# The router of an expert layer: logits placed between the row turns, three rank products, selections and gathering in halves

## The chip, the cores and the metric

The kernel runs on one core of a Trainium2 chip, in one launch. The metric is the device time of one execution in microseconds (us); the figure given for a kernel is the median of its runs.

## The reference

Two layers are computed, each a token mixer and a channel mixer, on 256 tokens of 1024 features. The change lies in the channel mixer of the second layer: each token is sent to its two best of eight experts, and each expert is a SwiGLU with weights of its own.

```python
def moe_swiglu(h, w_router, b_router, w_gate_e, w_up_e, w_down_e):
    t = h.reshape(n, d)                                   # n = 256 tokens, d = 1024
    logits = (t @ w_router).astype(jnp.float32) + b_router.astype(jnp.float32)
    top_val, top_idx = lax.top_k(logits, TOP_K)           # 2 of 8
    gates = jax.nn.softmax(top_val, axis=-1)
    e_flat = top_idx.reshape(-1)
    order = jnp.argsort(e_flat, stable=True)              # 512 pairs, sorted by expert
    ...
    yb = lax.map(expert_block, (xb, blk_e)).reshape(p, d) # swiglu of each expert on its tokens
    y = jnp.zeros((n, d), h.dtype).at[tok_sorted].add(yb[dest] * g_sorted[:, None].astype(h.dtype))
    return y.reshape(bsz, s, d)
```

## The kernel before

The order of work on each engine is written out by hand, one instruction stream for each engine; an instruction waits on semaphores, and whatever stands behind it on its engine waits too. Layer 0, layer 1's mixer, the router and the eight experts follow each other. All matrices are held with 128 partitions; 256 tokens are two blocks (`TB = 2`), 1024 features eight tiles (`KD = 8`). The PE multiplies plain float32 in two records for each product, and values marked float32r in one; where full precision is wanted from float32r, a value is split into a high and a low part, and the products of both are summed.

The router, in the order of the data:

- **Strips and logits.** The normalised activations `hT` (features by tokens) come tile by tile from ACT (`shift`). The PE multiplies each with the router's weights into four strips of one bank (L1282), then turns all of `hT` into token rows in the four banks of `Y` (16 transposes, L1286), then sums the four strips into logits (L1292), from the DVE's copy `s4` of the strips (L2261).
- **Choice.** The DVE adds the bias (L2264), takes the two best (L2268, L2271), makes one-hot rows `oh` (L2278) and their sum `Mm` (L2280, `routed`).
- **Rows in two parts.** ACT first computes an exponential for the gates (waits for the DVE's L2272), then, once `y_full` says that all rows are turned, copies the four banks of `Y` to `htok_hi` (float32r). The DVE subtracts to get `htok_lo` (L2284, four instructions).
- **Ranks.** Five PE products of `Mm` with a triangle and with ones (L1297 to L1301) count, for each token, the earlier tokens of its expert. The DVE reads them (L2287 and on), and works out for each pair its `slot` among 512 pairs sorted by expert.
- **Selections.** `sel` is a matrix of 256 tokens by 512 slots with a 1 where a token has a slot: for each of two blocks a comparison with `iota` (L2305) and a second that is added to it (L2308, `sel_ready`).
- **Gathering.** The PE multiplies `htok_hi` and `htok_lo` with `sel` into eight banks, one for each feature tile (L1312, L1313: 32 products of 512 columns). Banks 0 and 1 are `PG`, 2 to 5 are the four banks of `Y`, 6 and 7 are those of the logits and the ranks. ACT and DVE copy them by turns to `xs` (`xs_ready`).
- **First expert.** The PE waits for all eight copies (L1315) and for the table (L1316), then reads the expert's count and branches to the code written for that size (L638 to L659). The POOL engine waits for the same copies, reads where the expert's rows begin, and copies them to `xe` (L2532). The expert's first product (L1348) needs both.

The weights of the experts (42 MB each) come through one queue on SP into 14 slots; the first 14 transfers need nothing from the router, each later one waits until a slot has been read. `busy(bank, n)` is a helper that issues `n` float32 products of 256 columns whose result nobody reads (L818); the kernel has them already around its norms.

Of the kernel before, what the change touches and what calls it, by code (L numbers as in the profile page):

```python
# [16 lines left out]
F32 = mybir.dt.float32  # L17
# [3 lines left out]
ALU = mybir.AluOpType  # L21
# [3 lines left out]
P = 128  # L25
T, D, L = 256, 1024, 2
TB = T // P
KD = D // P
# [4 lines left out]
FF, NE = 3584, 8  # L33
# [22 lines left out]
PAIRS = 2 * T  # L56
# [231 lines left out]
def build(nc, ap, out, ypairs):  # L288
# [13 lines left out]
    with ExitStack() as ctx:  # L302
# [10 lines left out]
        Y = ps("Y", [P, 4, 512])  # L313
# [13 lines left out]
        hT = sb("hT", [P, KD, T])  # L327
# [11 lines left out]
        ones = sb("ones", [P, P])  # L339
# [37 lines left out]
        first = sb("first", [P, NE], I32)  # L377
# [68 lines left out]
        sel = cut_parts("ffn", TB, PAIRS)  # L446
# [16 lines left out]
        Mm = cut("route", TB, NE)  # L463
# [4 lines left out]
        slot = cut("route", 2 * TB)  # L468
# [7 lines left out]
        htok_hi, htok_lo = (h_parts[:, i, :, :].rearrange("p k t -> p (k t)").rearrange("p (b d) -> p b d", b=TB) for i in range(2))  # L476
# [9 lines left out]
        ident = con[:, C_ID:C_ID + P]  # L486
        tri = con[:, C_TRI:C_TRI + P]
        ident_r, caus_r, chunk_r = (con_parts[:, c:c + P] for c in (C_IDR, C_CAUS, C_MK))
        iota = con[:, C_IOTA:C_IOTA + PAIRS]
# [33 lines left out]
        tr_full = sem("tr_full")  # L523
        tr_free = [sem(f"tr_free{i}") for i in range(2)]
        y_full = sem("y_full")
# [45 lines left out]
        htok_ready = sem("htok_ready")  # L571
        hlo_ready = sem("hlo_ready")
        table_ready = sem("table_ready")
        sel_ready = sem("sel_ready")
        xg_full = sem("xg_full")
        xs_ready = sem("xs_ready")
# [25 lines left out]
        xg_banks = [PG[:, 0, :], PG[:, 1, :], Y[:, 0, :], Y[:, 1, :], Y[:, 2, :], Y[:, 3, :]] + tr  # L602
# [191 lines left out]
        def _(pe):  # L794
            mm = nc.tensor.matmul
# [13 lines left out]
            def take_tr(name):  # L809
                b = TR.bank(name)  # L810
                if TR.before(name):
                    pe.wait_ge(tr_free[b], TR.before(name))
                return tr[b]
# [437 lines left out]
            bank = take_tr("lam")  # L1251
# [25 lines left out]
            bank = take_tr("router")  # L1277
# [3 lines left out]
                g = 32 * (k % 4)  # L1281
                last = mm(bank[g:g + 32, 0:T], wr[:, k, :], hT[:, k, :], start=(k < 4), stop=(k >= 4))  # L1282
            last.then_inc(tr_full, 1)
            for k in range(KD):
                for b in range(TB):
                    last = nc.tensor.transpose(Y[:, 2 * b + k // 4, (k % 4) * P:(k % 4 + 1) * P],  # L1286
                                               hT[:, k, b * P:(b + 1) * P], ident)
            last.then_inc(y_full, 1)
            bank = take_tr("logit")
            pe.wait_ge(*tr_done("router"))  # L1290
            for b in range(TB):
                last = mm(bank[:, b * NE:(b + 1) * NE], s4[:, b * P:(b + 1) * P], strip_sum, start=True, stop=True)  # L1292
            last.then_inc(tr_full, 1)

            bank = take_tr("rank")
            pe.wait_ge(routed, 1)
            mm(bank[:, 0:NE], tri, Mm[:, 0, :], start=True, stop=True)  # L1297
            mm(bank[:, NE:2 * NE], ones[:, :], Mm[:, 0, :], start=True, stop=False)
            mm(bank[:, NE:2 * NE], tri, Mm[:, 1, :], start=False, stop=True)
            mm(bank[:, 2 * NE:3 * NE], ones[:, :], Mm[:, 0, :], start=True, stop=False)  # L1300
            mm(bank[:, 2 * NE:3 * NE], ones[:, :], Mm[:, 1, :], start=False, stop=True).then_inc(tr_full, 1)  # L1301


            pe.wait_ge(htok_ready, 4)
            pe.wait_ge(hlo_ready, 4)
            pe.wait_ge(sel_ready, TB)
            pe.wait_ge(*tr_done("logit"))
            pe.wait_ge(*tr_done("rank"))
            for k in range(KD):
                f = slice(k * P, (k + 1) * P)  # L1310
                for b in range(TB):
                    mm(xg_banks[k], htok_hi[:, b, f], sel[:, b, :], start=(b == 0), stop=False)  # L1312
                    last = mm(xg_banks[k], htok_lo[:, b, f], sel[:, b, :], start=False, stop=(b == TB - 1))  # L1313
                last.then_inc(xg_full, 1)
            pe.wait_ge(xs_ready, KD)  # L1315
            pe.wait_ge(table_ready, 1)  # L1316
            pe.sem_inc(ye_ready, 2)
            def landed_unit(e, *unit):
# [556 lines left out]
        def _(ve):  # L1875
# [3 lines left out]
            def mark(ins):  # L1879
                ins.then_inc(dve_seq, 1)  # L1880
                steps[0] += 1
                return ins

            def settle():

                ve.wait_ge(dve_seq, steps[0])
# [391 lines left out]
                    mark(V.tensor_scalar(oh[:, b, c, :], iota[:, 0:NE], ixf[:, b, c:c + 1], None, ALU.is_equal))  # L2278
            settle()
            V.tensor_tensor(Mm, oh[:, :, 0, :], oh[:, :, 1, :], ALU.add).then_inc(routed, 1)  # L2280
            for q in range(4):
                o = slice((q % 2) * 512, (q % 2 + 1) * 512)
                ve.wait_ge(htok_ready, q + 1)
                V.tensor_tensor(htok_lo[:, q // 2, o], Y[:, q, :], htok_hi[:, q // 2, o].bitcast(F32),  # L2284
                                ALU.subtract).then_inc(hlo_ready, 1)
            bank, free = tr_item("rank")
            mark(V.tensor_copy(total, bank[:, 2 * NE:3 * NE]))  # L2287
            settle()
# [12 lines left out]
            settle()  # L2301
            mark(V.tensor_reduce(slot, ohp.rearrange("p b c e -> p (b c) e"), AX.X, ALU.add))
            settle()
            for b in range(TB):
                mark(V.tensor_scalar(sel[:, b, :], iota, slot[:, 2 * b:2 * b + 1], None, ALU.is_equal))  # L2305
            settle()
            for b in range(TB):
                V.scalar_tensor_tensor(sel[:, b, :], iota, slot[:, 2 * b + 1:2 * b + 2], sel[:, b, :].bitcast(F32),  # L2308
                                       ALU.is_equal, ALU.add).then_inc(sel_ready, 1)
            ve.wait_ge(*tr_done("rank"))  # L2310
            mark(V.tensor_copy(row_of[:, :], slot))
            settle()
# [254 lines left out]
```

## Time and profile before

| | |
|---|---|
| Median of 3 runs (1731.25, 1731.34, 1742.16) | 1731.34 us |
| The profiled execution | 1729.92 us, its span 1728.1 us |
| PE busy | 1510.0 us (87% of the span) |
| DVE, ACT, POOL busy | 731.6, 561.6, 63.2 us |
| HBM read | 482.66 MB, 282 GB/s over the span |
| Chain that ended last | PE 79%, DMA 10%, issue 4%, DVE 3%, ACT 2%, POOL 1% |

The span runs from the first to the last instruction; the device time of the same execution is 1.8 us longer. The router lies between about 686 and 717 us of the span. Times in rows are microseconds from the span's start. "PEclk" is the granted clock of the PE: 1.00 stands for 2.4 GHz, 0.50 for 1.2 GHz. PEld is the PE's loading of weights, a "q" after an engine (PEldq, SPq) its sequencer.

### The profile page before, as it was taken

What the parts mean: (1) busy time and instruction counts of PE and PEld (TensorE: products, weight loads), DVE (VectorE), ACT (ScalarE), POOL (GpSimd) and SP (SyncE); (2) the same over time, 40 slices, a digit from 0 to 9 for tenths busy, and PEclk for the clock granted to TensorE, in tenths of its full rate; (3) what the DMA queues carried; (4) which work ended last, traced back from release to release, by engine and by line L of the source; (5) the groups of instructions that cost most, each with busy time, mean ns of one, the idle gap of its engine ahead of it and who ended that gap; (6) DMA issues with size and microseconds to landing.
All of it is one profiled execution on the core that took longest, in us unless ns stands there. A gap on an engine that the chain in (4) does not pass through costs nothing.

```text
span 1728.1 us, 29764 instructions
## 1 busy us (share of the span) xinstructions
PE 1510.0 (87%) x12028; PEld 1196.6 (69%) x12029; DVE 731.6 (42%) x1054; ACT 561.6 (32%) x777; POOL 63.2 (4%) x66
## 2 busy tenths in 40 slices
PE   5999989999999999665659999989996569999894
PEld 3868768999976776544447875489995458888552
DVE  2263165665534523300017871167661036666212
ACT  2134144444322321100007760055551035554101
POOL 0010000000010001000000000000000000000002
PEclk9999999999999999788878999989998879999898
DMA  9726466545452437499999999996667996555794
GB/s 356 274 99 240 179 244 269 198 176 203 140 190 73 171 146 288 193 424 423 425 424 427 413 389 414 425 391 262 262 250 295 424 423 268 219 219 219 301 426 153
DMA packets 74557, 488.85 MB, mean 283 GB/s; under 512 B 9792, under 2 KB 13920, under 8 KB 16544
## 3 DMA queue, kind: packets, MB, share of 16 engines
q1 hardware_dynamic: 72176, 479.94, 69.3%
q10 hardware_dynamic: 1648, 4.59, 0.7%
q8 instruction: 114, 1.87, 0.4%
q0 software_dynamic: 576, 2.10, 0.4%
q14 instruction: 43, 0.35, 0.1%
HBM read 482.66 MB, written 3.93 MB: 282 GB/s over the span
## 4 chain that ended last, share of the span: by engine, by line
PE 79%; DMA 10%; issue 4%; DVE 3%; ACT 2%; SPq 1%; POOL 1%; ACTq 0%; POOLq 0%; DVEq 0%
PE PG L1348 9%; DMA arena<-in_experts 6%; PE PG L921 6%; PE Y L947 5%; PE PG L1458 5%; PE PG L1392 5%; PE Y L1360 4%; PE TRB L1392 4%; PE Y L1420 4%; PE Y L955 3%; PE PG L923 3%; PE TRB L1398 3%; PE Y L1209 3%; PE PG L1398 3%; PE TRB L865 3%
## 5 line engine op out<-in xcount | busy, mean ns | idle before, releaser
L1348 PE MATMUL PG<-ring,mixT 128*32 128x128 f32 (+1 forms) x1920 | 117.0, 348 | 64.3 <-issue 64.3
L1541 ACT ACTIVATE parts<-ring 128x2048 fp32r<-128x2048 f32 x84 | 157.3, 1901 | 15.1 <-DMA ring<-in_weights 10.8
L2353 DVE COPY arena<-TRB 128x64 f32<-128x64 f32 (+1 forms) x70 | 17.6, 252 | 340.8 <-PE TRB L1334 340.8
L1348 PEld LDWEIGHTS PG<-ring,mixT 128*32 128x32 f32 (+1 forms) x1920 | 90.3, 138 | 94.7 <-issue 79.6
L921 PE MATMUL PG<-h_parts,parts 128*128 128x512 f32 x432 | 152.8, 394 | 1.4 <-DVE arena L2238 1.4
L1541 ACT ACTIVATE rope<-PG 64x128 f32<-64x128 f32 (+2 forms) x84 | 27.2, 324 | 377.9 <-PE PG L1348 353.5
L1348 PE MATMUL PG<-arena,mixT 128*32 128x128 f32 (+1 forms) x1664 | 100.0, 345 | 42.6 <-issue 42.6
L1348 PEld LDWEIGHTS PG<-arena,mixT 128*32 128x32 f32 (+1 forms) x1664 | 76.4, 135 | 70.4 <-issue 56.8
L923 PE MATMUL PG<-h_parts,parts 128*128 128x256 f32 x432 | 121.8, 282 | 0.0
L2223 DVE TENSOR_TENSOR parts<-ring,parts 128x2048 fp32r<-128x2048 f32 x42 | 95.1, 2290 | 39.1 <-ACT parts L1541 38.9
L2337 DVE TENSOR_TENSOR ring_parts<-ring,parts 128x2048 fp32r<-128x2048 f32 x42 | 95.0, 2288 | 20.3 <-PE Y L1411 18.0
L2337 DVE TENSOR_TENSOR parts<-arena,parts 128x2048 fp32r<-128x2048 f32 x42 | 95.3, 2288 | 17.5 <-PE Y L1411 14.9
L921 PEld LDWEIGHTS PG<-h_parts,parts 128*128 128x128 f32 x432 | 81.2, 188 | 19.4 <-DVE arena L2238 1.6
L947 PE MATMUL Y<-hT,ring 128*128 128x256 f32 x416 | 93.4, 385 | 0.0
L947 PEld LDWEIGHTS Y<-hT,ring 128*128 128x128 f32 x416 | 79.4, 193 | 11.6 <-issue 0.8
L923 PEld LDWEIGHTS PG<-h_parts,parts 128*128 128x128 f32 x432 | 81.3, 188 | 0.0
L1541 ACT ACTIVATE parts<-arena 128x2048 fp32r<-128x2048 f32 x42 | 78.9, 1902 | 3.6 <-PE PG L1458 3.6
L889 PE MATMUL Y<-parts 128*128 128x256 f32 x224 | 63.4, 283 | 0.2 <-DVE parts L2247 0.2
L891 PE MATMUL Y<-parts 128*128 128x256 f32 x224 | 63.4, 283 | 0.0
L890 PE MATMUL Y<-parts 128*128 128x256 f32 x224 | 63.4, 283 | 0.0
L1392 PEld LDWEIGHTS PG<-h_parts,scr_parts 128*128 128x128 f32 x224 | 37.3, 198 | 36.4 <-ACT scr_parts L1541 20.5
L1392 PE MATMUL PG<-h_parts,scr_parts 128*128 128x320 f32 (+1 forms) x224 | 45.7, 348 | 19.2 <-ACT scr_parts L1541 19.2
(366 smaller groups left out, 2721.4 us busy)
## 6 DMA issues: line engine op xcount, KB each, us to landing
ring<-in_experts SPq DMA_DIRECT2D x168, 1024.0 KB, 12.6
arena<-in_experts SPq DMA_DIRECT2D x168, 1024.0 KB, 16.3
ring<-in_weights SPq DMA_DIRECT2D x116, 1024.0 KB, 6.6
ring<-in_weights SPq DMA_DIRECT2D x4, 512.0 KB, 4.3
ypairs<-hT ACTq DMA_DIRECT2D x3, 512.0 KB, 6.6
tok<-in_x SPq DMA_DIRECT2D x1, 1024.0 KB, 9.3
result<-scr SPq DMA_DIRECT2D x2, 512.0 KB, 2.6
ring<-in_weights SPq DMA_DIRECT2D x2, 432.0 KB, 6.3
```

Of the source, the lines that this page charges most:

```text
L921: mm(PG[:, m, :].rearrange("p (i t) -> p i t", i=2), w_hi[d % SPLITS][:, c], h_parts[:, :, k, :], start=(k == 0), stop=False, skip_group_c ...
L923: last = mm(PG[:, m, 0:T], w_lo[d % SPLITS][:, c], h_hi[:, k, :], start=False, stop=(k == KD - 1), skip_group_check=True)
L947: last = mm(bank_part, ring[:, s, k, c:c + m], hT[:, k, :], start=(k == 0), stop=(k == KD - 1))
L1348: last = mm(bank[i * n:(i + 1) * n, 0:width], xe[:, k, 0:n], w[k // 4][:, k % 4, i * width:(i + 1) * width], start=(k == 0), stop=(k == KD ...
L1360: last = mm(o, actT[:, s % 2, f, 0:n], w[:, f, c:c + width], start=(s == 0 and f == 0), stop=(s == STAGES - 1 and f == 1))
L1392: last = mm(both, hi[:, k, i // 2, i % 2, :], h_parts[:, :, h * KD // 2 + k, 0:n], start=(h == 0 and k == 0), stop=False, skip_group_check ...
L1398: last = mm(bank[:, 0:n], lo[:, k, i // 2, i % 2, :], h_parts[:, 0, h * KD // 2 + k, 0:n], start=False, stop=(h == 1 and k == KD // 2 - 1) ...
L1420: last = mm(o, a[:, s % 2, f, :], w[:, f, c:c + width], start=(opens and s == 0 and f == 0), stop=(closes and s == STAGES - 1 and f == 1))
L1458: last = mm(bank, x[j][:, h * KD // 2 + k, :], w[:, k, :], start=(opens and k == 0), stop=(closes and k == KD // 2 - 1))
L1541: return nc.scalar.activation(out_, in_, func, **kw)
L2223: V.tensor_tensor(w_lo[d % SPLITS], ring[:, slot_of[slot_of_dense(d)], :, :].rearrange("p k c -> p (k c)"), w_hi[d % SPLITS].bitcast(F32), ...
L2337: V.tensor_tensor(w_lo_e[q % SLOTS_E], ring_e[q % SLOTS_E].rearrange("p k c -> p (k c)"), w_hi_e[q % HI].bitcast(F32), ALU.subtract).then_ ...
```

## The change

The strips' sum into logits moves in front of the last 12 of the 16 row turns. The five rank products become three, one of them with an operand repeated for both blocks. The DVE's two low-row subtractions of the second token block move behind the selections. The selections are made in two halves of 256 slots; the gathering of feature tiles 0 to 3 is split accordingly, with the second block's low rows as a separate pass at its end, and tiles 4 to 7 follow whole. Two groups of fillers (`busy`) are put before the wait for `routed` and before the gathering's waits. The PE's wait for `xs_ready` ahead of the experts is gone.

```diff
-            for k in range(KD):
-                for b in range(TB):
-                    last = nc.tensor.transpose(Y[:, 2 * b + k // 4, (k % 4) * P:(k % 4 + 1) * P],
-                                               hT[:, k, b * P:(b + 1) * P], ident)
-            last.then_inc(y_full, 1)
+            def turn_rows(*tiles):
+                for k in tiles:
+                    for b in range(TB):
+                        last = nc.tensor.transpose(Y[:, 2 * b + k // 4, (k % 4) * P:(k % 4 + 1) * P],
+                                                   hT[:, k, b * P:(b + 1) * P], ident)
+                return last
+
+            turn_rows(0, 1)
             bank = take_tr("logit")
             pe.wait_ge(*tr_done("router"))
             for b in range(TB):
                 last = mm(bank[:, b * NE:(b + 1) * NE], s4[:, b * P:(b + 1) * P], strip_sum, start=True, stop=True)
             last.then_inc(tr_full, 1)
+            turn_rows(*range(2, KD)).then_inc(y_full, 1)
 
             bank = take_tr("rank")
+            busy(bank, 2)
             pe.wait_ge(routed, 1)
-            mm(bank[:, 0:NE], tri, Mm[:, 0, :], start=True, stop=True)
-            mm(bank[:, NE:2 * NE], ones[:, :], Mm[:, 0, :], start=True, stop=False)
-            mm(bank[:, NE:2 * NE], tri, Mm[:, 1, :], start=False, stop=True)
-            mm(bank[:, 2 * NE:3 * NE], ones[:, :], Mm[:, 0, :], start=True, stop=False)
-            mm(bank[:, 2 * NE:3 * NE], ones[:, :], Mm[:, 1, :], start=False, stop=True).then_inc(tr_full, 1)
-
+            two = bank[:, NE:3 * NE].rearrange("p (i e) -> p i e", i=2)
+            mm(bank[:, 0:2 * NE], tri, Mm.rearrange("p b e -> p (b e)"), start=True, stop=False, skip_group_check=True)
+            mm(two, ones[:, :], Mm[:, 0:1, :].to_broadcast([P, 2, NE]), start=False, stop=False, skip_group_check=True)
+            mm(bank[:, 2 * NE:3 * NE], ones[:, :], Mm[:, 1, :], start=False, stop=True,
+               skip_group_check=True).then_inc(tr_full, 1)
+
+
+            busy(xg_banks[0], 4)
+
+            def gather(k, b, part, columns, first=False):
+                return mm(xg_banks[k][:, columns], part[:, b, k * P:(k + 1) * P], sel[:, b, columns],
+                          start=first, stop=(b == TB - 1 and part is htok_lo), skip_group_check=True)
 
             pe.wait_ge(htok_ready, 4)
+            pe.wait_ge(hlo_ready, 2)
+            for i in range(2):
+                columns = slice(i * PAIRS // 2, (i + 1) * PAIRS // 2)
+                pe.wait_ge(sel_ready, TB * (i + 1))
+                for k in range(KD // 2):
+                    gather(k, 0, htok_hi, columns, first=(i == 0))
+                    gather(k, 0, htok_lo, columns)
+                    gather(k, 1, htok_hi, columns)
+            every = slice(0, PAIRS)
+            pe.wait_ge(hlo_ready, 3)
+            for k in range(KD // 2):
+                gather(k, 1, htok_lo, every).then_inc(xg_full, 1)
             pe.wait_ge(hlo_ready, 4)
-            pe.wait_ge(sel_ready, TB)
             pe.wait_ge(*tr_done("logit"))
             pe.wait_ge(*tr_done("rank"))
-            for k in range(KD):
-                f = slice(k * P, (k + 1) * P)
-                for b in range(TB):
-                    mm(xg_banks[k], htok_hi[:, b, f], sel[:, b, :], start=(b == 0), stop=False)
-                    last = mm(xg_banks[k], htok_lo[:, b, f], sel[:, b, :], start=False, stop=(b == TB - 1))
-                last.then_inc(xg_full, 1)
-            pe.wait_ge(xs_ready, KD)
+            for k in range(KD // 2, KD):
+                gather(k, 0, htok_hi, every, first=True)
+                gather(k, 0, htok_lo, every)
+                gather(k, 1, htok_hi, every)
+                gather(k, 1, htok_lo, every).then_inc(xg_full, 1)
             pe.wait_ge(table_ready, 1)
             pe.sem_inc(ye_ready, 2)
...
             V.tensor_tensor(Mm, oh[:, :, 0, :], oh[:, :, 1, :], ALU.add).then_inc(routed, 1)
-            for q in range(4):
-                o = slice((q % 2) * 512, (q % 2 + 1) * 512)
-                ve.wait_ge(htok_ready, q + 1)
-                V.tensor_tensor(htok_lo[:, q // 2, o], Y[:, q, :], htok_hi[:, q // 2, o].bitcast(F32),
-                                ALU.subtract).then_inc(hlo_ready, 1)
+
+            def low_rows(b):
+                for q in (2 * b, 2 * b + 1):
+                    o = slice((q % 2) * 512, (q % 2 + 1) * 512)
+                    ve.wait_ge(htok_ready, q + 1)
+                    V.tensor_tensor(htok_lo[:, b, o], Y[:, q, :], htok_hi[:, b, o].bitcast(F32),
+                                    ALU.subtract).then_inc(hlo_ready, 1)
+
+            low_rows(0)
             bank, free = tr_item("rank")
...
-            for b in range(TB):
-                mark(V.tensor_scalar(sel[:, b, :], iota, slot[:, 2 * b:2 * b + 1], None, ALU.is_equal))
-            settle()
-            for b in range(TB):
-                V.scalar_tensor_tensor(sel[:, b, :], iota, slot[:, 2 * b + 1:2 * b + 2], sel[:, b, :].bitcast(F32),
-                                       ALU.is_equal, ALU.add).then_inc(sel_ready, 1)
+            for o in (slice(0, PAIRS // 2), slice(PAIRS // 2, PAIRS)):
+                for b in range(TB):
+                    mark(V.tensor_scalar(sel[:, b, o], iota[:, o], slot[:, 2 * b:2 * b + 1], None, ALU.is_equal))
+                settle()
+                for b in range(TB):
+                    V.scalar_tensor_tensor(sel[:, b, o], iota[:, o], slot[:, 2 * b + 1:2 * b + 2], sel[:, b, o].bitcast(F32),
+                                           ALU.is_equal, ALU.add).then_inc(sel_ready, 1)
+            low_rows(1)
             ve.wait_ge(*tr_done("rank"))
```

## Rows read from the trace of the kernel before

**Rows 1.** Chain that ended last, 684 to 720 us: start us, us, what

```profile
691.94 0.19 DVE ccol L2264
693.88 2.39 DVE h_parts L2284 x4
700.22 0.77 PE PG L1312
...
710.36 0.70 DVE arena L2325
...
714.61 2.28 issue
```

**Rows 2.** Engines over stretches: stretch, its us, busy us (instructions), PEclk, DMA, GB/s

```profile
694.00:696.00 2.00, 1.25 (x10) 1.19 (x10) 2.00 (x4) 1.04 (x3) 0.00 (x0) 0.82 1.00 422
702.00:704.00 2.00, 2.00 (x6) 1.55 (x5) 0.00 (x0) 0.60 (x1) 0.00 (x0) 0.50 0.00 0
705.00:706.00 1.00, 1.00 (x5) 0.76 (x4) 0.00 (x0) 0.29 (x1) 0.00 (x0) 0.73 0.00 0
```

**Rows 3.** Instructions in order of time, PE, DVE and ACT in the router

```profile
682.15 1.54 PE L818 MATMUL TRB<-con 128*128 128x256 f32 x6
...
689.59 1.97 PE L1286 MATMUL Y<-con,hT 128*128 128x128 f32 x16
689.70 0.42 DVE L2261 COPY s<-TRB 128x256 f32<-128x256 f32 x1 [1.28 <-PE TRB L1282]
691.39 0.51 PE L1292 MATMUL TRB<-con,s 128*128 128x8 f32 x4
693.00 2.04 ACT L1541 ACTIVATE h_parts<-Y 128x512 fp32r<-128x512 f32 x4
693.71 0.18 DVE L2280 TENSOR_TENSOR ccol<-ccol 128x16 f32<-128x16 f32 x1
694.03 0.36 PE L1297 MATMUL TRB<-ccol,con 128*128 128x8 f32 x2 [2.13 <-DVE ccol L2280]
694.91 0.37 PE L1301 MATMUL TRB<-ccol,ones 128*128 128x8 f32 x2
696.19 0.16 DVE L2287 COPY ccol<-TRB 128x8 f32<-128x8 f32 x1
697.67 0.88 DVE L2305 TENSOR_SCALAR parts<-con,ccol 128x512 fp32r<-128x512 f32 x2
698.59 1.41 DVE L2308 SCALAR_TENSOR_TENSOR parts<-con,ccol,parts 128x512 fp32r<-128x512 f32 x2
```

**Rows 4.** Groups by shape, DVE: count, busy us, mean ns of one

```profile
L1983 DVE SCALAR_TENSOR_TENSOR arena<-arena,rc 128x256 f32<-128x256 f32 x8 | 3.8, 478 | 0.0
L1979 DVE TENSOR_SCALAR arena<-arena,rc 128x256 f32<-128x256 f32 x8 | 2.8, 348 | 0.0
```

**Rows 5.** Instructions in order of time, PE in the dense layer

```profile
304.00 0.28 PE L891 MATMUL Y<-parts 128*128 128x256 f32 x1
304.36 0.28 PE L891 MATMUL Y<-parts 128*128 128x256 f32 x1
```

**Rows 6.** The PE's sequencer, by line: ns min/median/max, first and last start

```profile
L653 PEldq COMPARE_BRANCH  x1: 4132/4132/4132, 712.3 to 712.3; - x1
L653 PEldq COMPARE_BRANCH  x1: 6701/6701/6701, 797.3 to 797.3; - x1
L653 PEldq COMPARE_BRANCH  x2: 64/66/67, 1117.9 to 1118.1; - x2
L660 PEldq COMPARE_BRANCH  x1: 323/323/323, 1116.9 to 1116.9; - x1
```

**Rows 7.** Instructions in order of time, around that last branch, and the queue on SP

```profile
1116.18 3.65 PE L1360 MATMUL Y<-arena 128*64 128x512 f32 x16
...
716.89 6.46 PE L1348 MATMUL PG<-ring,mixT 128*32 128x128 f32 x128 [6.57 <-issue]
720.73 7.98 SPq L761 DMA_DIRECT2D ring<-in_experts  x7
```

## Prediction

> **What bounds the kernel now.** I read the page first: the PE is busy for most of the span, and the chain of waits lies mostly on it. That is an average over stages, so I went to the chain in the router alone. There it is no single engine: it goes from the PE's logits to the DVE's choice, through the DVE's four low-row subtractions (2.39 us), on to the gathering on the PE, the last copy on the DVE, and ends with 2.28 us of "issue" ahead of the first expert's product at 716.89 [rows 1]. Then the table of stretches, for the clock: it falls to 1.2 GHz between 694 and 696 us, after the PE had waited from 691.9 to 694.0 and then done only the small rank products; it is still at 1.2 GHz in 702 to 704 with the PE busy throughout, and is back at 2.4 GHz within 705 to 706 [rows 2, 3]. So the first 12 of 32 gathering products take 0.43 us each and the last 20 take 0.23 us; the whole takes 10.1 us, from 700.22 until the last eviction can start at 710.36 [rows 1].
>
> What an earlier first expert is worth is read from the weights' queue. Its transfers have all landed before 702 us (the DMA share in 702 to 704 is 0.00), and the next is issued at 720.73, when the first expert has read its first two slots [rows 2, 7]. The stream behind it waits for the router and nothing else, so each microsecond saved ahead of 716.89 should move the experts by one.
>
> **The change part by part**, in times of the profiled execution.
>
> Logits. The copy of the strips ends at 690.12, but the product that needs it starts at 691.39, behind 16 turns of 0.11 us each [rows 3]. With four turns ahead (done by 690.05) it waits for the copy alone. From the end of the DVE's one-hot sum (693.89) to the rank product is 0.14 us, and from the first logit product to the DVE's addition 0.55 us [rows 1, 3]; so the addition starts at 690.12 + 0.14 + 0.55 = 690.8 instead of 691.94: **-1.1 us**. Queued behind the new wait are the other 12 turns: from about 690.7 for 12 x 0.11 us, and drained at 692.3. ACT waits for them: its four copies start at 692.3 instead of 693.00, so of the 1.1 us it keeps 0.7.
>
> Low rows. The one-hot sum ends at 692.8; ACT's first copy (a fourth of 2.04 us, and some drain) is there at 692.9, which is late next. From there two subtractions instead of four, at 2.39 / 4 = 0.60 us: the DVE reads the ranks at 694.1 instead of 696.19 [rows 1, 3]. **-2.1 us** in all so far.
>
> Ranks and first fillers. Before, ten records took from 694.03 to 695.28, 0.9 us ahead of the read, so the three products (six records, 0.75 us) gain nothing by themselves [rows 3]. The first two fillers are four records; six of the kind take 1.54 us with the drain [rows 3], four some 1.0 us, from 692.05 to 693.0, just past the one-hot sum. Ranks are then there at 693.8, with a cover of 0.3 us before the DVE reads. At 1.2 GHz (0.43 us a record) the fillers end 0.8 us later and the cover is gone by 0.5 us. Cost taken: nothing; bounds 0 and +0.5.
>
> Selections in halves. They start at 697.67 - 2.1 = 695.6. The two pairs of 512 columns took 0.92 and 1.41 us [rows 3]. No row shows these forms at 256 columns into float32r; the nearest are single instructions of 348 and 478 ns at 256 columns [rows 4]; two of each with the overlap that the long ones show (0.88 and 1.41 us for two, so some 0.09 less than twice one) are 0.63 and 0.90 us, a half 1.57 us with the 0.04 between. The bounds are half of the whole (1.17) and the whole (2.33). First half at 697.15, second at 698.7, against 700.0 before: the halves cost 0.8 us of the DVE and still start the gathering **2.8 us** earlier, at 697.4. The low rows of the second block follow at 699.3 and 699.9; the table copy and gates behind them end near 701, before the DVE's first eviction.
>
> Gathering. 24 products of 256 columns and 20 of 512, instead of 32 of 512. In the dense layer the short form goes out every 0.12 us at 2.4 GHz (three in 0.36) [rows 5], so splitting costs nearly nothing: 24 x 0.12 + 20 x 0.23 = 7.5 us. The waits inside: the second half is needed at 698.85 and is there at 698.9; the third low row is needed at 700.3 and there at 699.3; the fourth at 701.3 against 699.9. So the second low rows are hidden behind the PE's own work by 1.0 and 1.4 us. The last result is there at 705.1 instead of 710.3, if the clock is held: **-5.2 us**, of which 2.3 are clock. Whether it is held hangs on the second fillers: eight records fill the PE from 693.8 to about 695.5; then it waits 1.9 us. The trace shows it fall after 2.1 us of waiting and 1.25 us of small products, which is worse than what the new order offers, but not by much [rows 2, 3].
>
> The removed wait. The PE began to pick its code at 711.06, when the last copy was in; its branch alone took 4132 ns from 712.3, and the first product came at 716.89, though POOL had `xe` ready at 714.61 [rows 1, 6]. So the PE's own 5.8 us set the start, not POOL's 3.55. Now the pick begins when the PE's sequencer has handed out the last gathering product. It runs ahead: at 1116.9 it branched while 16 products that began at 1116.18 still had 2.9 us to go [rows 6, 7]. So it starts between 702.2 and 705.1 and ends between 708.0 and 710.9; POOL (copies done at 705.9) has `xe` at 709.45. I take POOL as late next, for with 1.5 us of run-ahead the PE is there first: the first product at 709.6, **-7.3 us**. Without run-ahead it is -6.0.
> The Trainium skill ("Advanced Engine Details and Errata", Control Flow Timing) gives about 108 ns for a compare-and-branch; by that the PE would have been ready at 712.9, POOL would already be the bound, and the sum would stay at -5.2. The 4132 ns contradict it; its page "Runtime: NRT & Kernel Launch" (Instruction fetch mechanics) says that a taken branch to code not yet fetched must wait for a fetch, which fits the row.
>
> The sum is -7.3 us: 1729.92 - 7.3 = 1722.6 for an execution like the profiled one. The runs' median lies 1.4 us above that execution, so 1731.34 - 7.3 = **1724.0 us**. The bounds of the halves and of the run-ahead make it 1723.4 to 1726.1. Behind it, each change of expert starts at a clock that depends on what came before; the first 128 products at 1.2 GHz took 6.46 us [rows 7], so 2 to 3 us more or less there can't be excluded.
>
> **The rivals.**
> *The fillers don't hold the clock (the change doesn't do all it says).* The gathering starts at 1.2 GHz: 24 x 0.21 = 5.1 us; as before, the clock rises some 5.3 us after the first product, and 20 x 0.23 follow. The end is 2.3 us later: -5.0, **1726.3**. For it: the 1.9 us wait, and the fall in 694 to 696. Against: the PE is now busy for most of the time from 689 to 695.5. A clock that falls during the gathering lies between.
> *The fillers stand in the way.* If it is low already when they run, four records take 1.7 us and eight 3.4: ranks are 0.5 late, the gathering starts at 698.1 at 1.2 GHz and ends near 708.1: -4.3, **1727.0**. Against: the clock is 1.00 until after 694.
> *The gain is swallowed.* If the experts' stream had a bound of its own, the time would stay at **1731.3**. Against: the empty queue from 702 to 720.
> *Slower: code that has to be fetched.* Branches of the PE to an expert's code cost 64 ns in some cases and 6701 in others [rows 6], and a program with other instructions in the router puts all later code elsewhere. Two short ones that turn into long ones, where nobody else holds the expert back, cost 2 x 6.6 us: +13.2 - 7.3 = +5.9, **1737.2**. It decides from 1.1 such branches on. Nothing in the rows says which would turn; it may as well go the other way.
>
> **How the numbers follow.** Forecast 0.57, first rival 0.25, second 0.06, swallowed 0.06, slower 0.06. The range goes from 1720.5 (forecast, with 3 us gained at experts' starts) to 1729.5 (second rival with 2.5 us lost there). A measurement of this kernel tells about 1% (17 us) from no change; every case is nearer than that: within 1% 0.975, faster by more 0.01, slower by more 0.015.
>
> **What would show it.** In the changed kernel: logits added near 690.8; two subtractions ahead of the rank read at 694.1; the second pair behind the selections with the PE not waiting for it; granted clock 1.00 from 690 to 705; the gathering from 697.4 to 705.1; the PE's branch over before POOL's copy ends; the first expert at 709.6, and the queue's next issue 7.3 us earlier. The prediction is wrong if the clock reads 0.50 in the gathering, if the PE waits between the halves, if its branch still ends after POOL, or if the experts after 720 us don't move along.

## The result and the profile after

| | before | changed |
|---|---|---|
| Median of 10 runs (lowest to highest) | 1730.80 us (1726.33 to 1742.16) | 1720.99 us (1716.16 to 1724.46) |
| Ratio, 95% interval | | 0.9935 [0.9917, 0.9953] |
| Profiled execution, its span | 1729.92, 1728.1 us | 1722.04, 1720.3 us |
| PE busy | 1510.0 us | 1509.7 us |

The ratio stands for 11.2 us less, 8.1 to 14.4. Applied to the 1731.34 us of the prediction it is 1720.1 us, against a forecast of 1724.0 with a range from 1720.5, so it lies 0.4 us under the range; two later comparisons of kernels with the same router (0.9941 and 0.9945, below) give 1721.1 and 1721.8, inside it.

The chain that ended last in the changed kernel, from the logits to the first expert (start us, us, what), answers to [rows 1]:

```profile
690.01 0.58 PE TRB L1295 x4
690.59 1.38 PE Y L1287 x12
691.99 0.61 ACT h_parts L1561
692.62 1.29 DVE h_parts L2306 x2
693.91 0.09 DVE ccol L2311
...
695.95 0.89 DVE parts L2333 x2
696.85 0.14 issue
696.98 0.96 PE PG L1312 x6
...
702.89 1.88 PE TRB L1312 x8
704.79 0.70 DVE arena L2351
...
707.19 1.86 POOL mixT L2558
709.05 0.24 issue
709.29 6.03 PE PG L1368 x128
```

The logits stand ahead of the last twelve turns; two low-row subtractions are left in the chain; the gathering begins at 696.98; and the long "issue" ahead of the first expert's product, 2.28 us before, is 0.24 us behind POOL's copy. Engines over stretches of the changed kernel (as in [rows 2]: length, busy us of PE, PEld, DVE, ACT and POOL, granted clock, DMA share, GB/s):

```profile
694.00:696.00 2.00, 1.29 (x6) 0.78 (x5) 1.77 (x11) 0.06 (x1) 0.00 (x0) 1.00 1.02 430
696.00:698.00 2.00, 1.02 (x8) 1.05 (x9) 1.97 (x6) 0.00 (x0) 0.00 (x0) 1.00 1.00 422
702.00:704.00 2.00, 2.00 (x10) 1.61 (x9) 0.69 (x1) 0.74 (x2) 0.00 (x0) 1.00 0.06 8
```

The granted clock is 1.00 (2.4 GHz) in all three, where [rows 2] has 0.82 in 694 to 696 and 0.50 in 702 to 704. Instructions of the changed kernel in order of time, and its queue on SP (answering to [rows 3, 7]):

```profile
691.79 1.03 PE L818 MATMUL TRB<-con 128*128 128x256 f32 x4
...
693.31 1.97 PE L818 MATMUL PG<-con 128*128 128x256 f32 x8
693.83 0.15 DVE L2311 COPY ccol<-TRB 128x8 f32<-128x8 f32 x1
...
695.30 0.62 DVE L2330 TENSOR_SCALAR parts<-con,ccol 128x256 fp32r<-128x256 f32 x2
695.95 0.88 DVE L2333 SCALAR_TENSOR_TENSOR parts<-con,ccol,parts 128x256 fp32r<-128x256 f32 x2
...
696.98 0.96 PE L1312 MATMUL PG<-parts,h_parts 128*128 128x256 f32 x6 [1.69 <-DVE parts L2333]
```

```profile
713.12 7.03 SPq L761 DMA_DIRECT2D ring<-in_experts  x6
```

Behind the fillers (L818) the PE is still idle for 1.69 us ahead of the gathering, and the queue's next issue is 7.6 us earlier than in [rows 7] (7.4 if counted from the router's start, which is 0.25 us earlier here). The sequencer of the PE, in the changed kernel (answering to [rows 6]; ns min/median/max, first and last start):

```profile
L653 PEldq COMPARE_BRANCH  x1: 4282/4282/4282, 701.7 to 701.7; - x1
```

The same long branch, but it begins while the gathering has 3 us to run, and is over at 706.0; POOL ends at 709.05.

All steps of the router, in us since ACT's first instruction of the router's `shift` (685.68 us in the trace of before, 685.43 in the changed one), which takes out what earlier code does:

| | before | changed | moved | forecast |
|---|---|---|---|---|
| DVE reads the ranks | 10.51 | 8.40 | -2.11 | -2.1 |
| Gathering starts | 14.54 | 11.55 | -2.99 | -2.8 |
| Gathering ends | 24.64 | 19.33 | -5.31 | -5.2 |
| First expert's product | 31.21 | 23.86 | **-7.35** | -7.3 |

So the router did what was forecast, step by step, within 0.2 us. What the runs show beyond it is 11.2 - 7.35 = 3.9 us by this comparison (0.8 to 7.0); the later experiments ask where it comes from.

### The profile page after: what moved, and what is told of

Read it like the earlier page. It is cut to its first block, busy times and chain, and to the rows that moved or that the text cites. A ratio compares the mean times of both kernels' runs of the same rounds, so it can differ in the third digit from the quotient of the medians.

```text
span 1720.3 us, 29807 instructions
## 1 busy us (share of the span) xinstructions
PE 1509.7 (88%) x12048; PEld 1198.9 (70%) x12049; DVE 731.8 (43%) x1058; ACT 561.5 (33%) x777; POOL 63.2 (4%) x66
## 4 chain that ended last, share of the span: by engine, by line
PE 79%; DMA 10%; issue 4%; DVE 3%; ACT 2%; SPq 1%; POOL 1%; ACTq 0%; POOLq 0%; DVEq 0%
PE PG L1368 9%; PE PG L921 6%; PE Y L947 5%; PE PG L1412 5%; PE PG L1478 5%; PE TRB L1412 4%; PE Y L1380 4%; DMA arena<-in_experts 4%; PE Y L1440 4%; PE Y L955 3%; DMA ring<-in_experts 3%; PE PG L923 3%; PE TRB L1418 3%; PE Y L1209 3%; PE PG L1418 3%
## 5 line engine op out<-in xcount | busy, mean ns | idle before, releaser
L1561 ACT ACTIVATE parts<-ring 128x2048 fp32r<-128x2048 f32 x84 | 157.3, 1901 | 16.3 <-DMA ring<-in_weights 11.2
```

The costliest lines, as they stand in the source:

```text
L1561: return nc.scalar.activation(out_, in_, func, **kw)
```

## Experiments

Below, "router" is the time from that first instruction to the first expert's product, "rest" what follows up to the span's end, both from the profiled execution of each run.

### The parts of the router

**Without fillers.** The changed kernel less these lines:

```diff
-            busy(bank, 2)
-            busy(xg_banks[0], 4)
```

> The changed kernel without its two groups of fillers. If they hold the clock: it reads 0.50 at the gathering's start, which takes 2.3 us more, so router 26.2 us and the time 5.0 us under before (ratio 0.997). If they do nothing: clock 1.00 through the gathering, router 23.9 us, ratio as for the changed kernel.

Ratio 0.9961 [0.9948, 0.9974], router 25.62 us. Stretches of its trace:

```profile
700.00:702.00 2.00, 0.00 (x0) 0.00 (x0) 1.79 (x12) 0.28 (x1) 0.00 (x0) 0.60 0.98 414
...
704.00:706.00 2.00, 2.00 (x11) 2.00 (x11) 1.86 (x6) 0.00 (x0) 0.00 (x0) 0.50 0.50 209
```

The PE stands still, the clock falls to 1.2 GHz, and the gathering, which starts at the same 11.56 us, ends 1.76 us later. The fillers are worth 1.76 us, of the 2.3 that were expected.

**Halves undone.** Selections and gathering whole again, fillers kept:

```diff
-            for i in range(2):
-                columns = slice(i * PAIRS // 2, (i + 1) * PAIRS // 2)
-                pe.wait_ge(sel_ready, TB * (i + 1))
...
+            pe.wait_ge(sel_ready, TB)
...
-            for o in (slice(0, PAIRS // 2), slice(PAIRS // 2, PAIRS)):
+            for o in (slice(0, PAIRS),):
```

> The changed kernel with selections and gathering whole again; low rows, fillers, logits and ranks as changed. The prediction's terms: the gathering starts 0.9 us later (a whole selection takes 2.3 us, a half 1.5) and takes 0.1 us less, so router 24.7 us. Rival: the PE's wait ahead of it grows to 2.6 us and the clock falls, then up to 2.3 us more, 27.0 us, with 0.50 in the row of the gathering.

Ratio 0.9952 [0.9932, 0.9972], router 26.12 us: nearer to the rival. Its stretches:

```profile
696.00:698.00 2.00, 0.20 (x1) 0.23 (x2) 1.96 (x4) 0.00 (x0) 0.00 (x0) 1.00 0.99 418
698.00:700.00 2.00, 2.00 (x7) 1.54 (x7) 1.43 (x6) 0.00 (x0) 0.00 (x0) 0.63 0.42 176
700.00:702.00 2.00, 2.00 (x7) 1.55 (x6) 0.00 (x0) 0.00 (x0) 0.00 (x0) 0.51 0.01 4
```

The gathering starts 0.80 us later (12.35), as the selections say, but here the clock falls soon after it starts, although the fillers are there, and it ends 2.26 us later. The halves are worth 0.80 us of earlier start and 1.46 us of a shorter gathering, with the clock. That it is the longer wait which loses the clock is not shown: the kernel with the second low rows put back (below) keeps the halves, and its PE is idle for longer, 2.89 us against 2.49 here, and starts the gathering later (12.75), yet its clock stays at 1.00. The gathering's first products in that kernel and in this one, and the stretches ahead of it in that kernel:

```profile
699.45 0.96 PE L1312 MATMUL PG<-parts,h_parts 128*128 128x256 f32 x6 [2.89 <-DVE parts L2334]
```

```profile
697.80 2.29 PE L1312 MATMUL PG<-parts,h_parts 128*128 128x512 f32 x6 [2.49 <-DVE parts L2331]
```

```profile
696.00:698.00 2.00, 0.55 (x3) 0.15 (x1) 1.79 (x11) 0.00 (x0) 0.00 (x0) 1.00 1.02 430
698.00:700.00 2.00, 0.55 (x4) 0.58 (x5) 1.93 (x7) 0.00 (x0) 0.00 (x0) 1.00 0.99 418
```

**The wait on `xs_ready`, put back and taken out alone.** In the changed kernel `+ pe.wait_ge(xs_ready, KD)` behind the gathering; in the kernel before the same line taken away:

> The changed kernel with the PE's wait for all eight copies back ahead of the experts. If the PE's 5.8 us of picking its code set the start in the kernel before, the first product comes 5.8 us after the last copy and not 3.8: router 25.9 us instead of 23.9, time 2 us over the changed kernel. If POOL sets it anyway: 23.9.

> The kernel before with only that wait taken away. By the first theory: the PE picks its code while the copies still run, POOL's copy is late next, the first product comes at some 3.8 us after the last copy instead of 5.8, so router 29.2 us (31.2 before) and 2 us faster. By the second: 31.2 and no difference.

Put back: ratio 0.9965 [0.9951, 0.9979], router 26.14 us, the gathering unmoved. The chain there:

```profile
708.66 1.86 POOL mixT L2559
710.52 2.53 issue
713.06 2.95 PE PG L1369 x49
```

The "issue" of 2.53 us is back between POOL and the first product, 2.29 us more than in the changed kernel. Taken out of the kernel before: ratio 0.9989 [0.9969, 1.0009], router 28.74 us, first product 0.24 us behind POOL's copy. The wait is worth 2.3 us in the changed kernel and 2.5 in the kernel before (31.21 - 28.74), and POOL is late next.

**Logits behind the turns; second low rows ahead of the rank read.** One step each put back in the changed kernel:

```diff
-            turn_rows(0, 1)
+            turn_rows(*range(KD)).then_inc(y_full, 1)
...
-            turn_rows(*range(2, KD)).then_inc(y_full, 1)
```

> The changed kernel with the product that sums the logits put back behind all the row turns; instruction counts and all else stay. If the step was priced rightly, 1.1 us: the rank read and the selections come 1.0 to 1.2 us later, and the router takes 24.9 us (24.7 to 25.1) in place of 23.9. If VectorE's low rows were the later of the two anyway, it stays within 0.2 us of 23.9.

```diff
+            low_rows(1)
...
-            low_rows(1)
```

> The changed kernel with the second block's low rows put back ahead of the rank read. If the step was priced rightly, the rank read comes 1.0 to 1.4 us later and the router takes 25.1 us (24.9 to 25.3) in place of 23.9; the gathering's last products no longer wait for these rows. If the gathering had enough other work, part of the delay is made up and the router takes 24.3 or less.

One execution each, 1722.60 and 1720.95 us, which say little by themselves; the traces do. Logits: rank read 0.91 us later, router 24.76, just under the expected delay. Low rows: rank read 1.19 us later, router 25.05. Both delays go through to the first product unshortened.

**Fillers alone in the kernel before:**

```diff
+            busy(bank, 4)
...
+            busy(xg_banks[0], 10)
```

> The kernel before with filler products alone: four ahead of the wait for the routing and ten ahead of the gathering, 56 matrix instructions more. If TensorE's wait for the arena's load and its branch set the first expert product, the gathering runs at the full clock and ends some 3.5 to 5 us earlier, the router from ScalarE's first shift to the first expert product still takes 31.2 us (30.5 to 31.5), and what is gained in time, if anything, comes from the place of the code (up to 0.0025). If the clock of the gathering sets the first product, the router falls to 26 to 28 us.

Ratio 0.9973 [0.9959, 0.9987]; router 28.10 us, in neither expected place. The gathering starts where it did and ends at 22.20 instead of 24.64, 2.4 us earlier; ten fillers leave the PE idle for only 0.58 us ahead of it, and the clock is held at 1.00 although the selections are whole. My first expectation was drawn wrongly: the wait on `xs_ready` ends with the last copy, which follows the gathering, so it moves along; the PE's branch happened to be 0.65 us shorter as well (3485 ns).

### The same two kernels again

> The changed kernel once more, nothing edited, for a second trace and more times. Theory 1 (the gain is the router's alone): from ACT's first shifted tile to the first expert's product 23.9 us as in the first trace (31.2 before), time 7.4 us under the kernel before (ratio 0.9957), and what the first comparison showed beyond that is scatter. Theory 2 (something behind the router got faster too): the same 23.9 us in the router, but the time is again 10 us or more under before (ratio 0.994 or less), and the stretch from the first expert's product to the end is shorter than the 1011.2 us of before by 2 to 4 us.

> The kernel before, nothing edited: how far two sets of runs of one kernel lie apart, and a second trace of it. Both theories: ratio 1.000 within 0.002, router 31.2 us. Theory 2 adds that the PE's branch back from the fifth expert, 4156 ns in the first trace and 321 ns in that of the changed kernel, is again near 4 us; theory 1 takes it for chance, so it may as well be 0.3 us.

The changed kernel again: 0.9941 [0.9918, 0.9964], router 23.87, rest 1005.3 us (1011.0 in its first trace). The kernel before against itself: 0.9997 [0.9981, 1.0012], router 30.63, rest 1011.3. The router repeats to 0.01 us in the changed kernel and to 0.6 in the one before, where the gathering ended 0.38 us earlier the second time and the PE's branch, which counts there, was 0.2 us shorter (3932 ns). The rest scatters by several microseconds, and so does what lies ahead of the router: it begins between 684.88 and 693.32 us in the traces of this document.

### Does the place of the code give the other microseconds?

The changed kernel has 40 more PE instructions ahead of the experts' code, and in its trace one long jump is gone: the PE's return from the fifth expert. By the sequencer's rows, first in the kernel before, then in the changed one:

```profile
L660 PEldq COMPARE_BRANCH  x1: 4156/4156/4156, 1303.2 to 1303.2; - x1
```

```profile
L660 PEldq COMPARE_BRANCH  x1: 321/321/321, 1299.1 to 1299.1; - x1
```

In the traces with the long jump the stretch from the sixth expert's copy on POOL to the seventh's took 92.5 to 95.4 us, without it 88.1 to 91.4 (92.1 with the longest pad below). That was the theory: the mechanism of the "code that has to be fetched", with the sign turned. To move code without changing work, waits that are already satisfied went behind the kernel before's rank products, two to an instruction (20, 40, 64, 128 or 8 times):

```diff
+            for _ in range(20):
+                pe.wait_ge(routed, 1)
+                pe.wait_ge(y_full, 4)
```

> The kernel before with 40 waits on semaphores that are already satisfied, ahead of the gathering's waits, where the PE has nothing to do for 4.9 us: it only moves all later code of the PE by about as many instructions as the change does. Theory 1: no difference, ratio 1.000 and router 31.2 us. Theory 2 in the form that the place of the code matters: 2 to 4 us faster, with the PE's long branches in other places.

> The kernel before with 80 waits on TensorE that are already satisfied, which take 40 instructions, put behind the rank products: the code of the experts lies as far on as in the changed kernel, and the router's work is that of before. If the place of the code is what gave the changed kernel its extra 3 to 5 us: the branch back from the fifth expert (near 1300 us) is short, under 600 ns, the router stays at 31.2 us from ScalarE's first shift to the first expert product, and the time is 0.997 to 0.9985 of the kernel before. If the extra came from the router's work or from chance: the branch takes some 4100 ns as before and the time is 1.000 of it, within 0.0015.

20 instructions: 0.9985 [0.9967, 1.0003]; 40: 0.9979 [0.9960, 0.9998]. The router stays (31.30, 31.05), the jump is short in both:

```profile
L660 PEldq COMPARE_BRANCH  x1: 326/326/326, 1307.0 to 1307.0; - x1
```

That spoke for the theory, though barely beyond the intervals. Against it: if the jump cost 3 to 4 us, the kernels with the changed parts that still have it (without fillers, whole, and the next one) would have gained that much less beyond their router. They gained 1.2, 3.2 and 2.1 us beyond it by their ratios, those with the short jump (changed, again, wait put back, without fillers but moved) 3.9, 2.9, 1.0 and 2.1. The opposite move, the changed kernel with its fillers' time in fewer, longer products (512 or 384 columns, two of the four places ahead of the router), some 28 instructions less:

> The changed kernel with the same filler time in fewer instructions: fillers of 512 or 384 columns in place of twice or half as many of 256, at four places of and just before the router. The PE's later code then lies about 12 instructions behind where it lies in the kernel before, instead of 40; the router should not notice (23.9 us). Theory of the place of the code: the PE's branch back from the fifth expert is near 4 us again, as in both traces of the kernel before and in that without fillers (16 instructions further), and not 0.3 us as with 20 or 40 instructions more; the time rises by some 4 us over the changed kernel, to a ratio of 0.996 to 0.997. Chance: 0.3 us and a ratio of 0.994.

0.9945 [0.9926, 0.9964], router 23.80: the jump is longer (1730 ns, and the next branch 6064), the time isn't. Then single executions at three other places:

> The changed kernel with 48 satisfied waits on TensorE in 24 instructions behind the second fillers: the code of the experts lies 64 instructions further on than in the kernel before, in place of 40. If what makes the jump back from the fifth expert long is the code's place within a block that repeats every 64 instructions, the jump is long again (3500 to 4200 ns near 1300 us) and the copy for the seventh expert comes 93 to 95 us behind the sixth's, in place of 88 to 91. If any place from 20 instructions on is short, the jump stays under 600 ns.

> The kernel before with 128 satisfied waits in 64 instructions behind the rank products: the experts' code lies 64 instructions further on. By a block of 64 instructions the jump back from the fifth expert is long (some 4100 ns, as in the kernel before); if it is a larger block or any later place is short, under 600 ns.

> The kernel before with 256 satisfied waits in 128 instructions behind the rank products. By a block of 64 or 128 instructions the jump back from the fifth expert is long (some 4100 ns); else under 600 ns.

The changed kernel 24 further on: 1723.75 us, router 23.81, jump short (321 ns). The kernel before 64 further on: 1730.97 us, jump short (321 ns). So no block of 64. With 128 the pad itself delays the gathering by 8 us (router 37.72; 1737.93 us), and other jumps become long. All eight returns of the PE's loop in that trace:

```profile
L660 PEldq COMPARE_BRANCH  x8: 208/4438/6023, 802.5 to 1705.0; - x8
```

The median return took 330 ns in the kernel before and 4438 ns here; five of the eight took 3.5 to 6.0 us. Yet its rest took 1012.6 us against 1011.2. Some 20 us of longer jumps (all branches of the PE behind the first expert's product took 56.5 us there, 37.2 in the kernel before) go with 1.4 us more, which is no more than the rest scatters from trace to trace: nearly all of it was hidden.

The last three are timed to set two places of the same work against each other (for the third, 24 such instructions in the changed kernel without fillers, whose other place is the first experiment above, from an earlier comparison):

> The kernel before with 16 satisfied waits in 8 instructions behind the rank products, the control of the two longer ones: the same kind of edit, and by the runs so far the jump back from the fifth expert should still be long at this place (some 4000 ns). If the long jump is what costs, the time is 1.000 of the kernel before, within 0.0015, and the longer pads, timed beside it, are 0.0015 to 0.0025 below it; if it costs nothing, all three are the same within 0.0015.

> The kernel before with 64 instructions of satisfied waits, now timed: its jump back from the fifth expert is short (321 ns in the look). If the long jump costs 2 to 4 us: 0.9977 to 0.9988 of the kernel before. If it costs nothing: 1.000, within 0.0015.

> The changed kernel without its fillers, its code moved back to the place of the changed kernel by 24 instructions of satisfied waits. The router takes 25.6 us as without them. If the place is what the changed kernel gained by: the jump back from the fifth expert is short, and the time is 0.9940 to 0.9950 of the kernel before, where without the pad it was 0.9961. If it isn't: 0.9961, within 0.0015.

| | jump back from the fifth expert | ratio [95%] |
|---|---|---|
| before + 8 | 1794 ns (next branch 6804) | 1.0003 [0.9989, 1.0017] |
| before + 64 | under 600 ns | 0.9998 [0.9986, 1.0010] |
| changed, no fillers | 3514 ns | 0.9961 [0.9948, 0.9974] |
| the same + 24 | under 600 ns | 0.9956 [0.9944, 0.9969] |

Both pairs differ by 0.0005, less than 1 us, inside their intervals; each difference is known to some 3 us. The theory isn't confirmed as an explanation of 3 to 4 us: where the jump was taken away with the work unchanged, the time was lower in two of three padded kernels (once inside its interval) and not in the third, and the pairs timed for it differ by nothing that can be told from zero. The traces are as divided. Among those of the kernel before and its variants, the rest took 1008.8 to 1011.3 us in four with a long jump and 1010.4 to 1012.6 in six with a short one, so nothing was gained there; among those with the changed parts, 1010.7 to 1014.4 in three with a long one and 1005.3 to 1011.0 in seven with a short one.

## Why the prediction was right and wrong

**What bounds the kernel** was read rightly: the experts' stream waits for the router, and moved with it. The queue's next issue came 7.6 us earlier (7.3 forecast), and the "swallowed" rival is out.

**Logits and low rows**: -2.11 us at the rank read, -2.1 forecast. Put back singly they cost 0.91 and 1.19; the price of 1.1 for the logits was 0.2 too high and the 1.0 left for the low rows 0.2 too low, so that the sum came out so near is luck.

**Ranks and first fillers**: two fillers took 1.03 us (1.0 forecast) and hid inside the wait for the one-hot sum; no cost.

**Halves**: a half took 695.30 to 696.83, 1.53 us (1.57 forecast, between bounds of 1.17 and 2.33, from single instructions of 256 columns [rows 4]). By its own overlap of 0.09 us the terms give 0.61 + 0.87 + 0.04 = 1.52 and not 1.57, and the lower bound of its sum is 1723.6 and not 1723.4 (1724.0 less 1.57 - 1.17). The gathering starts 0.2 us earlier than forecast. What the prediction didn't see is that the clock hung on the halves too: with the selections whole the same fillers didn't hold it. Why they didn't stays open, since the longer wait in the kernel with the low rows put back did no harm.

**Clock**: held, 1.00 until past the gathering, so the first rival is out. The price that it named, 2.3 us, was 1.76 without the fillers in the changed kernel and 2.4 in the kernel before.

**The removed wait**: POOL is late next, at 709.05 (709.45 forecast, 0.25 of the difference being the router's earlier start), and the PE follows after 0.24 us. The PE's pick began earlier than either bound: its branch alone starts at 701.7, with products until 704.76 still to be done, so it ran ahead by 3 us and more, where 1.5 was taken. With 4.28 us of branch it was ready 3 us before POOL. The Trainium skill's 108 ns for a compare-and-branch ("Advanced Engine Details and Errata", Control Flow Timing) is contradicted by 4282 ns, as by 4132 before. The removed wait is worth 2.3 us here because the branch is long: where the wait stands, a branch shorter by 0.65 us (fillers alone) brought the first product 0.65 us closer to the gathering's end.

**The step that failed** is the last of the sum: that nothing but the router moves, with "2 to 3 us more or less" behind the first expert's product as its bound. The three kernels with the same router (changed, again, and with longer fillers) give 0.9935, 0.9941 and 0.9945, 0.9940 on the mean: 1731 x 0.0060 = 10.4 us, of which 7.35 are the router. About 3 us remain; with intervals of some 0.002 each the mean is known to about 2 us, so this is 1 to 5 us. The term was set at zero and measures about -3, and the first comparison, with 3.9, is the highest of the three. The traces put it behind the first product as well: the rest took 1005.3 to 1011.0 us, 1009.0 on the mean, in four traces with the router at 23.8 us, and 1008.8 to 1012.6, 1011.3 on the mean, in seven of the kernel before, its repeat and its pads (the longest left out). That is 2.3 us, and single traces scatter by more. The same reckoning for the other kernels, ratio less what their own router gained, bears on how much is the changed router's: 1.0 to 3.2 us in the four others with changed parts, 1.9 on the mean, but also -1.3 to 3.5, 0.8 on the mean, in seven timed sets of the kernel before and its variants, so part of the 3 us may be nothing that the changed router did.

**Its cause stays open.** The place of the code was the one candidate that a row of the traces named, and it isn't confirmed: the long jumps move as instructions are added, but time doesn't follow them reliably. The three padded kernels without the jump gained 2.6, 3.6 and 0.3 us, each known to 2 or 3, so a share of some 2 us isn't excluded either. The traces give no other stretch that is shorter in all kernels with the changed router. A higher granted clock elsewhere isn't seen: span times one less the granted clock, the time lost to the lower clock, is 96.9 us on the mean of 102 executions of the kernel before and 90.8 of 23 with the same router as the changed kernel, 6.2 less, and the router's own stretch gives 4.6 to 6.6 of it in the traces. The rival "code that has to be fetched" named the same kind of jump, but its price (6.6 us for each jump where nobody else holds the expert back) doesn't hold for the 128-instruction pad: five long returns, and a rest 1.4 us longer. Before the first expert the same kind of branch did count, because the PE's own wait kept it from running ahead.

## What to carry to other kernels

A wait that comes just ahead of a jump to other code costs the jump as well: hand the engine its jump while its last products still run, and wait on the far side. Price fillers together with the work that follows them, and read the granted clock of each variant: four fillers held it with the selections in halves, over 1.69 and over 2.89 us of idle PE, and lost it with the selections whole over 2.49; ten, which left 0.58 us, held it with the selections whole. Where the experiments are worth 1 to 3 us and single executions scatter by 8 and more, read the stage's own time from the trace, where it repeats to 0.1 us with the changed router (to 0.9 with that of before), and use the medians only for what no stage shows.

## What the runs showed of the hardware that was not expected

- Which jump of the PE is long depends on where the code lies: 40 instructions more took the return from the fifth expert from 4156 to 321 ns; 128 more made five other returns 3.5 to 6.0 us long. The Trainium skill ("Runtime: NRT & Kernel Launch", Instruction fetch mechanics) says that a taken branch to code outside the fetched pages must wait for a fetch; the rows fit that, though they don't show the fetch, and they show how little such waits can cost: 19.3 us more of branches went with a rest 1.4 us longer.
- Satisfied waits are not free in number: the gathering started at 15.53 us with 64 such instructions and at 22.58 with 128, 7.05 / 64 = 0.11 us for each; up to 40 they hid in the PE's wait for the selections (14.66 against 14.54).
- With the selections whole the PE's clock fell during the first products of the gathering (0.63 in 698 to 700 us), not during the 2.49 us of waiting ahead of them (1.00 in 696 to 698). A longer wait behind the same fillers, 2.89 us with the second low rows put back, was followed by no fall at all: the length of the wait alone doesn't tell whether the clock is held.
